# U and V rows gathered as one 8 KB row per pick, and the first weight tile projected in one piece

### What is the reference?

```python
def peer_ffn(h, w_q, sub_keys, u_emb, v_emb):   # h (tokens, 1024); u_emb, v_emb (16384, 1024) f32
    qh = (hc @ w_q).reshape(n, PEER_HEADS, 2, PEER_DK // 2)
    s = jnp.einsum("nhpd,hpkd->nhpk", qh, sub_keys)
    s1, i1 = lax.top_k(s[:, :, 0], PEER_TOPK)
    s2, i2 = lax.top_k(s[:, :, 1], PEER_TOPK)
    ...
    top_s, pos = lax.top_k(cand_s, PEER_TOPK)
    idx = jnp.take_along_axis(cand_i, pos, axis=-1)
    g = jax.nn.softmax(top_s, axis=-1).astype(hc.dtype)
    act = jax.nn.gelu(jnp.einsum("nd,nhkd->nhk", hc, u_emb[idx]))
    return jnp.einsum("nhk,nhkd->nd", g * act, v_emb[idx])
```

### What was edited?

The host joins `peer_u` and `peer_v` to one table with rows of 2,048 elements. A pick is one gather of 128 rows of 8 KB into one of 10 pair buffers: VectorE reads the first half, TensorE the second. A pair is free when TensorE has added its V half. Batches are of 2 picks instead of 4; the places of the queries, key scores and copies within a head stay at the same picks, and `weights` runs behind every even pick. The tenth pair lies where `h2` was, so its first gather waits for the copy of `h2`, and the last step writes to `work` instead. At the start, `first_project` is gone: the first tile waits for all eight chunks and goes through `project` as the others do.

```diff
-        UBUFS, VBUFS = 10, 10
-        u_buf = [ada_reg.take(D) for _ in range(8)] + [macc[:, r, :] for r in range(2)]
-        v_buf = [wide.take(D) for _ in range(9)] + [macc[:, 2, :]]
+        PAIR_BUFS = 10
+        uv_buf = [ada_reg.take(2 * D) for _ in range(4)] + [macc[:, 0:2, :].rearrange("p a n -> p (a n)")]
+        uv_buf += [wide.take(2 * D) for _ in range(4)] + [first_pair]
...
-        BATCH = 4
-        V_LAG = 8
+        BATCH = 2
...
-            def first_project():
-
-                hi_lo = parts_of(0)
-                out = bank(PROJ_BANKS[0])[:, 0:SPAN]
-                for k in range(KD):
-                    pe.wait_ge(h_lo, k + 1)
-                    for a, b in PARTS:
-                        last = nc.tensor.matmul(out, hi_lo[a][:, k * P:(k + 1) * P], hp[:, k, b, SPAN0:SPAN0 + SPAN],
...
             for i in range(NCONV):
+                if i == 0:
+                    pe.wait_ge(h_lo, KD)
                 wait_split(pe, i)
-                if i == 0:
-                    first_project()
-                else:
-                    project(i, 1, i, SPAN)
+                project(i, 1, i, SPAN)
...
-                    pe.wait_ge(v_in[n % VBUFS], 16 * (n // VBUFS + 1))
+                    pe.wait_ge(uv_in[n % PAIR_BUFS], 16 * (n // PAIR_BUFS + 1))
...
-                                                v_buf[n % VBUFS][:, h * HALF:(h + 1) * HALF], start=(n == 0),
+                                                uv_buf[n % PAIR_BUFS][:, D + h * HALF:D + (h + 1) * HALF], start=(n == 0),
...
-                if part == 2 and h + 3 < PH:
+                if part == 4 and h + 3 < PH:
                     key_scores(h + 3)
...
-                if part == 1 and h + 3 < PH:
+                if part == 2 and h + 3 < PH:
                     copy_queries(h + 3)
-                if part == 3 and h + 3 < PH:
+                if part == 6 and h + 3 < PH:
                     copy_scores(h + 3)
-                if part == 3 and h + 2 < PH:
+                if part == 6 and h + 2 < PH:
                     exps(h + 2)
...
-            def gather_u(n):
+            def gather(n):
                 if n % TOPK == 0:
                     pool.wait_ge(idx_done, n // TOPK + 1)
                 if n == 0:
                     pool.wait_ge(macc_done, NADA)
-                if n >= UBUFS:
-                    pool.wait_ge(dot_done, n - UBUFS + 1)
...
+                if n == PAIR_BUFS - 1:
+                    pool.wait_ge(h2_ps_done, 1)
+                if n >= PAIR_BUFS:
+                    pool.wait_ge(f_mm, n - PAIR_BUFS + 1)
+                pool.indirect_dma_start(uv_buf[n % PAIR_BUFS], None, io["peer_uv"],
+                                        bass.IndirectOffsetOnAxis(ap=idx[:, n:n + 1], axis=0)).then_inc(uv_in[n % PAIR_BUFS], 16)
...
-                nc.vector.tensor_tensor_reduce(prod, u_buf[n % UBUFS], banks(Y_BANKS), 1.0, 0.0, ALU.mult, ALU.add,
+                nc.vector.tensor_tensor_reduce(prod, uv_buf[n % PAIR_BUFS][:, 0:D], banks(Y_BANKS), 1.0, 0.0, ALU.mult, ALU.add,
...
-                if n % BATCH == 2 and n >= BATCH:
+                if n % BATCH == 0 and n >= BATCH:
                     weights(n // BATCH - 1)
```

More of the change, by code:

```diff
@@ L235, in build @@
         wide.again()
-        h2 = wide.take(D)
+        first_pair = wide.take(2 * D)
+        h2 = first_pair[:, 0:D]
         h2T = wide.take(KD, P)
@@ L372, in build @@
         idx_done = sem("idx_done")
-        u_in = [sem(f"u_in{i}") for i in range(UBUFS)]
-        v_in = [sem(f"v_in{i}") for i in range(VBUFS)]
+        uv_in = [sem(f"uv_in{i}") for i in range(PAIR_BUFS)]
         dot_done = sem("dot_done")
@@ L595, in _ @@
                 turn(n)
-            def first_project():
-                hi_lo = parts_of(0)
-                out = bank(PROJ_BANKS[0])[:, 0:SPAN]
-                for k in range(KD):
-                    pe.wait_ge(h_lo, k + 1)
-                    for a, b in PARTS:
-                        last = nc.tensor.matmul(out, hi_lo[a][:, k * P:(k + 1) * P], hp[:, k, b, SPAN0:SPAN0 + SPAN],
-                                                start=(k == 0 and (a, b) == PARTS[0]),
-                                                stop=(k == KD - 1 and (a, b) == PARTS[-1]))
-                last.then_inc(piece_mm, 1)
             for i in range(NCONV):
+                if i == 0:
+                    pe.wait_ge(h_lo, KD)
                 wait_split(pe, i)
-                if i == 0:
-                    first_project()
-                else:
-                    project(i, 1, i, SPAN)
+                project(i, 1, i, SPAN)
                 for n in TURNS_AFTER.get(i, ()):
@@ L1036, in gather_u @@
                     pool.wait_ge(macc_done, NADA)
-                if n >= UBUFS:
-                    pool.wait_ge(dot_done, n - UBUFS + 1)
[L1039 to L1052, removed]
+                if n == PAIR_BUFS - 1:
[4 more added lines that the diff above has]
+                                        bass.IndirectOffsetOnAxis(ap=idx[:, n:n + 1], axis=0)).then_inc(uv_in[n % PAIR_BUFS], 16)
+            for n in range(NPICK):
+                gather(n)
         @block.vector
@@ L1438, in product @@
             def product(n):
-                v.wait_ge(u_in[n % UBUFS], 16 * (n // UBUFS + 1))
+                v.wait_ge(uv_in[n % PAIR_BUFS], 16 * (n // PAIR_BUFS + 1))
                 if n == 0:
@@ L1463, in _ @@
             inverse(TT + 2, f_ssq, f_ms, f_std)
-            c.then_wait(v, nc.vector.scalar_tensor_tensor(h2, banks(F_BANKS), rstd[:, TT + 2:TT + 3], row(3), ALU.mult,
+            c.then_wait(v, nc.vector.scalar_tensor_tensor(work, banks(F_BANKS), rstd[:, TT + 2:TT + 3], row(3), ALU.mult,
                                                           ALU.mult))
@@ L1467, in _ @@
                 cols = slice(h * HALF, (h + 1) * HALF)
-                nc.vector.tensor_tensor(x_own[:, cols], x_own[:, cols], h2[:, cols], ALU.add).then_inc(out_done, 1)
+                nc.vector.tensor_tensor(x_own[:, cols], x_own[:, cols], work[:, cols], ALU.add).then_inc(out_done, 1)
 def slab_rows(core):
@@ L1508, in lay_out @@
     shared["keys_t"] = a["peer_keys"][0].reshape(SUB, PK, P).transpose(2, 0, 1)
-    shared["peer_u"] = a["peer_u"][0]
-    shared["peer_v"] = a["peer_v"][0]
+    shared["peer_uv"] = np.concatenate([a["peer_u"][0], a["peer_v"][0]], axis=1)
     shared = {n: np.ascontiguousarray(v) for n, v in shared.items()}
```

### What did one profiled run look like?

One profiled execution on the slowest core, in us unless ns is written; L12 is line 12 of the kernel. 1 busy time (PEld: TensorE's weight loads), 2 busy tenths in 40 slices (PEclk: granted clock), 3 DMA queues, 4 the chain that ended last, 5 costly groups with the idle time before them and its releaser, 6 DMA issues.

```text
span 665.7 us, 5904 instructions; the slowest of 8 cores (640.8 to 665.7 us)
## 1 busy us (share of the span) xinstructions
PE 464.0 (70%) x1844; PEld 235.2 (35%) x1844; DVE 366.2 (55%) x959; ACT 159.1 (24%) x365; POOL 245.1 (37%) x267
## 2 busy tenths in 40 slices
PE   2569999998988407863647819583865985756685
PEld 0037655544537402332324304331432431212232
DVE  0068999976896844835354509144552763333431
ACT  1277442145232101301030103103013131100120
POOL 2000000000000656654725545372735665747430
PEclk9997999999998858996969778795968999798999
DMA  8986977697799799999989897987989999999981
GB/s 244 341 261 172 294 263 237 179 331 253 249 315 317 219 323 324 331 327 322 322 289 311 281 314 241 320 279 255 312 283 321 326 324 338 333 329 322 359 356 48
DMA packets 48865, 192.47 MB, mean 289 GB/s; under 512 B 5377, under 2 KB 5633, under 8 KB 44609
## 3 DMA queue, kind: packets, MB, share of 16 engines
q0 software_dynamic: 36864, 134.23, 61.4%
q1 hardware_dynamic: 11970, 57.86, 27.1%
HBM read 191.55 MB, written 0.52 MB: 289 GB/s over the span
## 4 chain that ended last, share of the span: by engine, by line
another core or an unknown queue 22%; PE 22%; DVE 20%; DMA 13%; issue 11%; POOL 5%; ACT 4%; SPq 2%; DVEq 0%
PE ps L790 15%; DMA wide_reg<-in_w_in_t 6%; DVE conv_reg L1145 4%; DVE macc L1131 4%; DMA macc<-in_peer_v,idx 3%; DVE wide_reg L1445 3%; DMA wide_reg<-in_peer_v,idx 2%; PE ps L765 2%; POOL wide_reg L1045 2%; POOL ada_reg L1039 2%; DVE wide_reg L1072 1%; DMA ada_reg<-in_w_ada 1%; PE ps L577 1%; ACT conv_reg L986 1%
## 5 line engine op out<-in xcount | busy, mean ns | idle before, releaser
L790 PE MATMUL ps<-wide_reg,conv_reg 128*128 128x512 f32 x232 | 126.2, 695 | 110.5 <-ACT conv_reg L986 66.0
L1039 POOL DMA_INDIRECT ada_reg<-in_peer_u,idx x104 | 98.1, 943 | 251.3 <-DVE idx L1385 213.4
L1445 DVE CUSTOM_DVE_ANT_0 wide_reg<-ada_reg,ps 128x1024 f32<-128x1024 f32 x104 | 126.2, 1214 | 56.5 <-issue 37.6
L1045 POOL DMA_INDIRECT wide_reg<-in_peer_v,idx x116 | 108.7, 937 | 128.7 <-PE ps L790 71.0
L790 PE MATMUL ps<-wide_reg 128*128 128x512 f32 x232 | 110.6, 619 | 26.0 <-issue 15.9
L790 PEld LDWEIGHTS ps<-wide_reg,conv_reg 128*128 128x128 f32 x232 | 49.7, 223 | 179.4 <-issue 108.0
L790 PEld LDWEIGHTS ps<-wide_reg 128*128 128x128 f32 x232 | 43.6, 195 | 90.8 <-issue 81.0
L577 PE MATMUL ps<-wide_reg 128*128 128x416 bf16 (+2 forms) x456 | 55.3, 285 | 1.6 <-DVE wide_reg L1072 1.3
L577 PEld LDWEIGHTS ps<-wide_reg 128*128 128x128 bf16 x456 | 38.5, 103 | 18.3 <-DVE wide_reg L1072 1.7
L1287 DVE MAX8 best<-conv_reg 128x8 f32<-128x128 f32 x16 | 4.3, 289 | 68.1 <-issue 43.4
L1131 DVE SCALAR_TENSOR_TENSOR macc<-ada_reg,silu_c,macc 128x2048 f32<-128x2048 f32 x16 | 37.6, 2348 | 2.5 <-DMA ada_reg<-in_w_ada 2.2
(11 more groups left out here) (184 smaller groups left out, 523.3 us busy)
## 6 DMA issues: line engine op xcount, KB each, us to landing
ada_reg<-in_w_ada SPq DMA_DIRECT2D x20, 1024.0 KB, 8.9
wide_reg<-in_w_in_t SPq DMA_DIRECT2D x20, 512.0 KB, 6.6
wide_reg<-in_w_out SPq DMA_DIRECT2D x4, 1024.0 KB, 13.6
qkv_reg<-in_wq_t SPq DMA_DIRECT2D x4, 1024.0 KB, 24.5
slab_reg<-in_xs SPq DMA_DIRECT2D x6, 512.0 KB, 22.0
qkv_reg<-in_w_ada SPq DMA_DIRECT2D x3, 1024.0 KB, 21.4
slab_reg<-in_wq_t SPq DMA_DIRECT2D x3, 1024.0 KB, 16.1
wide_reg<-in_peer_v,idx POOLq DMA_INDIRECT x116
```

The lines of the kernel that those rows point to most:

```text
L790: last = nc.tensor.matmul(bank(F_BANKS + h), diag[n % DIAGS], v_buf[n % VBUFS][:, h * HALF:(h + 1) * HALF], start=(n == 0), stop=(n == NPI ...
L1039: pool.indirect_dma_start(u_buf[n % UBUFS], None, io["peer_u"], bass.IndirectOffsetOnAxis(ap=idx[:, n:n + 1], axis=0)).then_inc(u_in[n % U ...
L1045: pool.indirect_dma_start(v_buf[n % VBUFS], None, io["peer_v"], bass.IndirectOffsetOnAxis(ap=idx[:, n:n + 1], axis=0)).then_inc(v_in[n % V ...
L1445: nc.vector.tensor_tensor_reduce(prod, u_buf[n % UBUFS], banks(Y_BANKS), 1.0, 0.0, ALU.mult, ALU.add, dots[:, n:n + 1]).then_inc(dot_done, 1)
```

### How long did it take before?

| | |
|---|---|
| device time, median of 3 | 665.54 us (662.04 to 666.64) |
| the profiled execution | 667.63 us, span of its slowest core 665.7 us |
| spans of the 8 cores | 640.8 to 665.7 us |
| TensorE matmul busy | 464.0 us (70%) |
| VectorE busy | 366.2 us (55%) |
| ScalarE busy | 159.1 us (24%) |
| GpSimd busy | 245.1 us (37%) |
| DMA, whole span | 192.47 MB, mean 289 GB/s |
| DMA of the gathers' queue | 36,864 packets, 134.23 MB, 61.4% of the engines' span |

### What was expected?

The prediction took the gather stream from 218 us on, 134.23 MB with unchanged bytes, as the bound. 665.5 - 17 (stream) - 11 (end) + 3 (front) gave about 641 us, range 622 to 657.

### Faster or slower?

| | before | after |
|---|---|---|
| device time, median of 4 | 666.09 us (662.04 to 667.25) | 637.84 us (637.2 to 639.16) |
| spans of the 8 cores | 640.8 to 665.7 us | 630.1 to 636.4 us |
| first gather, core 3 | 218.3 us | 216.4 us |
| packets of the gathers' queue | 36,864 | 18,432 |

A forecast was written before the change was run, and what follows sets the result against it.

The forecast's parts named there:

- The stream, forecast 17 us less: Gathers from 218 us on: with gaps closed, 134.23 MB at about 329 GB/s takes 408 us instead of 425.
- strongest rival: Eight cores share the memory rate, so filling gaps lowers everybody's: near 672 us; within 1% 0.11, slower by over 1% 0.05.
- set aside as shown by no row: Gather stream: 8 KB rows might also raise the rate; no size given and not counted in the sum.
- a loop of waits: Gather stream: POOL waits 52.5 us for TensorE, TensorE 55.9 us for ScalarE, ScalarE 74.8 us ahead of the key-score copy.
- GpSimd issued twice as many gathers but was not the bound: Gather stream: POOL (GpSimd) issues half as many gathers after the change but was not the bound; no gain counted.
- The end, forecast 11 us less: After the last row lands: TensorE's 15.7 us of work shrinks to one pair's 4 to 5 us, 11 us less.
- The front, forecast 3 us more: Before the gathers: 21 first-tile matmuls move behind the last token chunk, 6 us, half counted because TensorE has gaps.

### Why the time came out where it did

**Main cause.** The kernel ends with 400 us of gathers, 134.23 MB for each core, at the rate that a core gets while all eight stream. That rate went from a mean of 322.6 to 338 GB/s for each core (320 to 500 us, all eight cores): 134.23 MB take 416 us at the one and 397 us at the other, 19 of the 28 us. It took two things together, long rows and many transfers in flight. With two 4 KB gathers per pick put back alone the kernel took 668.1 us (ratio 0.9986), at 320.5 GB/s. With one 8 KB gather, but only 6 pair buffers instead of 10, it took 660.7 us where the full change took 639.7 us on the same chip, at 323.4 GB/s. With one 8 KB gather and batches of 4 picks it took 671.2 us, at 323.1 GB/s, as each pair is held longer and a transfer is 8 us in the queue instead of 20; some 7 us of that time are a longer end. And many transfers in flight alone are not enough: in the kernel before, with 4 KB rows, the four cores that ran beside a core without gaps had theirs mostly 27 to 34 us in the queue and got 322 to 329 GB/s. Why packets then take longer stays open.

**The stream, forecast 17 us less: near in size, wrong in its reason.** Core 3 had a DMA share of 0.88 to 0.94 where most others had 0.99, and the forecast was that closing the gaps lets it run at the 329 GB/s of its full stretches. On core 3 the way from the first gather to the last landing fell from 424.7 us (218.3 to 643.0) to 402.4 us (216.4 to 618.8), 22.3 us. But 329 GB/s was no spare capacity. In the kernel before, cores 0 and 1 together had 650 GB/s with gaps on core 1, and cores 4 and 5 had 651 with none. With the gaps closed on all cores and 4 KB rows (two gathers per pick put back) the mean was 320.5 GB/s, no more than before. The old kernel with nothing but batches of 2, where V is still gathered eight picks behind U, kept the gaps (296 and 302 GB/s on two cores, mean 318.3), and on one chip the two took 668.1 us without gaps and 670.1 us with them. Closing gaps only shared the same rate out evenly, which is what the forecast had named as its strongest rival; the gain came from what that forecast had set aside as shown by no row, a higher rate of long rows. That the forecast came near here was luck. The engines' time for the same bytes fell from 408.7 to 395.8 us.

**The slowest core.** That the gaps lay on core 3 and core 1 alone is worth a smaller part: core 3 ended 12 us and more behind the medians of the dies (665.7 against 649.8 and 653.5 us), and after the change 3 to 4 us (636.4 against 633.5 and 632.6). That profile shows more of it than most executions do. On the chip where both were timed side by side, over 9 executions before and 4 after, the mean of the eight cores fell from 655.3 to 634.2 us and the slowest core from 662.6 to 637.6 us: 21 us came to all cores and 4 us from the spread. The forecast put the gaps down to a loop of waits, from V rows gathered eight picks behind U and from batches of four. The lag is borne out, the batches are not: with batches of 2 alone in the old kernel the same two cores kept their gaps and the time stayed at 670.1 us (ratio 1.0008); with batches of 2 and U and V landing together all cores of the profile ended within 10 us, even at 4 KB rows. Why it is these two cores was not tried.

**"GpSimd issued twice as many gathers but was not the bound": right for the rate, too simple for the chain.** On the slowest core GpSimd was 5% of the chain before and 0% after, and 6% with the two gathers put back. After a stall it refills the queue at 1.2 us for half a pair. But that is not what held the rate down: with the two gathers put back, a core whose DMA share was 1.00 and whose gathers stayed some 20 us in the queue, as after the change, got 325 GB/s and not 338. The size of the rows and the number of packets changed together, and no run parts those two.

**The end, forecast 11 us less: mis-sized.** From the last landing to the last matmul it took 15.8 us before and 10.7 us after, 5.2 us less. The forecast counted one pair after the last landing, 4 to 5 us with its product, gelu, diagonal and two matmuls (1.3 us). The program has two matmul calls for a pick, but the profile of before records 464 matmuls for the 116 picks in one group of buffers, four for a pick. And the end of after shows 16 matmuls for four picks in 8.85 us, with a granted clock of 0.66 in 620 to 625 us, behind 1.8 us of product, gelu and diagonal. So a pick costs TensorE some 2 us, and two batches stood in a row. Before it was 36 matmuls, nine picks; with the 8 KB gather and batches of 4 it was 32 in 16.3 us. So the small batches gave most of what the end gained.

**The front, forecast 3 us more: did not come.** The first gather of core 3 left at 216.4 us instead of 218.3, and with the first tile in chunks again the kernel took 640.65 us beside 639.71 us, both on one chip. TensorE idles longer at 44 us (1.17 of 4 us busy instead of 2.38) and catches up from 52 to 60 us, with 80 matmuls instead of 48.

The sum for core 3: 1.9 in front, 22.3 of stream and 5.2 at the end are 29.4 us, measured 29.3. The forecast of 641 us was near partly by luck: it put the gain 6 us too high at the end, 5 us too low in front and 5 us too low in the stream.

### What carries over to other kernels?

When several cores gather from a shared memory, read the rate of all of them before you count a core's gaps as time to be won: here pairs of cores had 650 GB/s whether one of them stalled or not. One long row per index together with more transfers in flight raised it (338 GB/s for each core), and neither did without the other (323 GB/s with long rows and few in flight, 322 to 329 with short rows and many). So buffers count by how long they are held: smaller compute batches gave back four buffers' worth of transfers, and a time on the chain from issue to landing (20 us or 8 us) shows it where the DMA share (0.99 or 0.98) hardly does. Compare two close kernels on one chip: one and the same kernel took 645.2 us on one chip here and 640.7 us on another.

### What did the runs show of the hardware?

- The mean busy share of the DMA engines stays at 0.97 to 0.99 with only about 2.5 MB in flight (an estimate from 8 us in the queue), but the rate is 323 GB/s instead of the 338 with about 6.8 MB. Packets of the same 8 KB take longer then (404.5 and 410.0 us of engine time for all, against 395.8). With packets of 4 KB the rate is 322 to 329 GB/s on cores 4 to 7 of the kernel before, even with about 9 MB in flight. What lengthens them stays open.
- The last core of the kernel before got 416 GB/s from 630 to 640 us, when core 2 had 14 GB/s and no other core over 264, at a share of 1.03; with all eight at work none had over 339 from 320 to 500 us. Core 3 of before:

```profile
630.00:640.00 10.00, 7.79 (x16) 2.71 (x16) 4.77 (x10) 1.48 (x5) 6.47 (x7) 1.00 1.03 416
```

- One indirect gather costs GpSimd 0.94 us and one issue each 1.2 us, with rows of 4 KB or of 8 KB alike (943 and 942 ns mean).
